# Weight splits one unit later in a gated-branch encoder step on eight Trainium2 cores

## The chip, the cores and the metric

The kernel runs on all 8 NeuronCores of one Trainium2 chip, each core on its own slice of the tokens, with no exchange between them. The metric is the device time in microseconds of the slowest core, the median of several runs. The profile is one execution, shown for its slowest core unless a row says otherwise. Engines are PE (matrix multiplies; PEld is its weight load), DVE (VectorE), ACT (ScalarE), POOL (GpSimd) and SP (SyncE, which only issues DMAs here).

## The reference, cut to what matters

One layer over 2048 prompt frames and 64 sample frames, 1024 channels: an input projection of 10240 columns, four branches that mix tokens, gates, a projection of each branch, a merge, an output projection, a norm and a residual.

```python
h = rmsnorm(x, g_pre[l])
proj = h @ w_in[l]
(a_u, a_v, a_z, b_a, b_b, b_z, c_x, c_z, d_b, d_c, d_x, d_z,
 gate_logits) = jnp.split(proj, SPLITS, axis=-1)
v_n = layernorm(a_v, ln_v_g[l], ln_v_b[l])
out_a = gmlp_spatial(a_u, v_n, w_s[l], b_s[l]) * jax.nn.silu(a_z)
glu = b_a * jax.nn.sigmoid(b_b)
...
out_b = jax.nn.silu(layernorm(cb, ln_b_g[l], ln_b_b[l])) * jax.nn.silu(b_z)
...
merged = gates[:, :, 0] * (out_a @ w_branch[l, 0])
merged = merged + gates[:, :, 1] * (out_b @ w_branch[l, 1])
...
y = merged @ w_out[l]
x = x + rmsnorm(y, g_post[l])
```

## The kernel before

Each core holds 264 own tokens (and a halo of earlier ones) with the channels on the partitions. All weights pass through once: the list `UNITS` cuts them into 104 units of 128 x 1024 values (512 KB), numbered 0 to 103 in the order in which PE uses them. The names are the pieces of the projection: `BB` and `BA` are the conformer branch (units 0 to 7), `V` is the value part of the gMLP branch (8 to 11), `CX` and `CZ` the pooling branch (12 to 19), `AU` and `AZ` the rest of gMLP (20 to 27), then gates `G` and branch projections `BR` of the first two phases with the short convolution `DC DX DB DZ` between them, more gates, `BZ` (87 to 90), gate unit 91, `BR` of the last phase (92 to 95) and the output projection `O` (96 to 103).

PE multiplies in a short format, so each unit is split in two: a high part, which is the rounded weight, and a low part, which is what the rounding lost. The activations are split in the same way, and three products of parts are summed, 24 matmuls for a unit (16 wider ones for a `V` unit). The path of one unit's weights is:

- SP, `load` (line 398, issue at L402): the DMA of unit u into slot u % 7 of the ring `w_raw`, as soon as PE has finished unit u - 7 (`acc_done`). The low parts are written over the raw weights in the same ring, so this wait can't be earlier.
- ACT, `high` (line 527, copy at L533): waits for the landing, writes `w_hi`.
- DVE, `low` (line 668, subtraction at L672): waits for the high part, writes `w_lo`.
- PE waits for the low part of a unit before its first matmul (L1096 for most units, L1114 and L1132 for `V`).

Units up to 8 are split by hand-placed calls. For the others every engine walks the same list of units, and ACT and DVE put the split of a later unit in front of their work on the current one:

```python
if READY <= u + HI_AHEAD < NU:        # ACT, L594
    high(u + HI_AHEAD)
if READY <= u + LO_AHEAD < NU:        # DVE, L837
    low(u + LO_AHEAD)
```

After that ACT and DVE do what the current unit's result needs, and mostly wait for PE's result first. So the split stands in each engine's queue ahead of a wait for PE, and the constants say how many units ahead. Since these queues run in order, a split that waits for its DMA also holds what is behind it.

Three places of the program are spoken of below. In the first, DVE scales the results of `BB` and `BA` (`scale_first`, L700), ACT takes a sigmoid (L539) and DVE multiplies (`glu`, L706). In the second, the `CX`/`CZ` units, DVE forms window sums (L728 to L739) and normalised values (L892), and waits once for POOL, which masks the mixing weights (L495). In the third, the `BZ` units, ACT takes a sigmoid (L539), DVE multiplies twice (L718, L931, into `res`), ACT rounds the result (`split_high`, L550, into `out_hi`), POOL subtracts (`split_low`, L455, into `out_lo`), and the first panel of unit 92 (`BR`, 3, 0) needs all four rounded channels, one behind the other. In ACT's queue `split_high` of a `BZ` unit stands behind the `high` of the next step.

Of the kernel before, what the change touches and what calls it, by code (L numbers as in the profile page):

```python
# [178 lines left out]


SLOTS = 7
HI_AHEAD, LO_AHEAD = 5, 4

READY = 9

# [1137 lines left out]
```

## Time and profile before

| what | value |
|---|---|
| median of 3 runs | 343.01 us (342.84 to 344.08) |
| the profiled execution's own time | 343.97 us |
| its span on the slowest core, core 3 | 342.2 us |
| spans of the 8 cores | 339.7 to 342.2 us |
| PE busy | 328.1 us (96%) |
| DVE busy | 269.4 us (79%) |
| ACT busy | 203.5 us (59%) |
| POOL busy | 117.1 us (34%) |
| chain that ended last, PE's part | 91% |

The span counts from the first to the last instruction of a core; the execution's own time holds some 1.8 us around it. Matmuls overlap each other, so the start of one and the start of the next say more than their durations. The digits over 40 slices show PE at nine tenths or more from the fifth slice almost to the end.

### The profile page before, as it was taken

What the parts mean: (1) busy time and instruction counts of PE and PEld (TensorE: products, weight loads), DVE (VectorE), ACT (ScalarE), POOL (GpSimd) and SP (SyncE); (2) the same over time, 40 slices, a digit from 0 to 9 for tenths busy, and PEclk for the clock granted to TensorE, in tenths of its full rate; (3) what the DMA queues carried; (4) which work ended last, traced back from release to release, by engine and by line L of the source; (5) the groups of instructions that cost most, each with busy time, mean ns of one, the idle gap of its engine ahead of it and who ended that gap; (6) DMA issues with size and microseconds to landing.
All of it is one profiled execution on the core that took longest, in us unless ns stands there. A gap on an engine that the chain in (4) does not pass through costs nothing.

```text
span 342.2 us, 6805 instructions; the slowest of 8 cores (339.7 to 342.2 us)
## 1 busy us (share of the span) xinstructions
PE 328.1 (96%) x2572; PEld 321.8 (94%) x2572; DVE 269.4 (79%) x399; ACT 203.5 (59%) x359; POOL 117.1 (34%) x122
## 2 busy tenths in 40 slices
PE   7699999999999999999999999999999999899990
PEld 7699879999999999999999999999999999899990
DVE  2779998689987987689999999988887558696534
ACT  3766465345544777757766788678864566453210
POOL 0013223624425999805357693000000103254003
PEclk9899999999999999999999999999999999999996
DMA  7999975545445666555555565655665655453003
GB/s 165 309 309 243 291 211 165 182 152 179 125 144 165 194 189 186 187 180 188 175 178 174 182 197 188 176 182 185 184 184 178 189 163 182 148 183 125 2 0 126
DMA packets 17663, 60.46 MB, mean 177 GB/s; under 512 B 1952, under 2 KB 3232, under 8 KB 17632
## 3 DMA queue, kind: packets, MB, share of 16 engines
q1 hardware_dynamic: 17200, 59.64, 56.9%
q8 instruction: 20, 0.33, 0.4%
q10 hardware_dynamic: 432, 0.41, 0.4%
q14 instruction: 11, 0.09, 0.1%
HBM read 58.63 MB, written 1.40 MB: 175 GB/s over the span
## 4 chain that ended last, share of the span: by engine, by line
PE 91%; DMA 4%; DVE 2%; POOL 1%; ACT 0%; issue 0%; DVEq 0%; SPq 0%; ACTq 0%
PE acc L1096 84%; PE acc L1114 3%; DMA xa<-in_first_t 2%; DMA w_raw<-in_w_all 1%; PE acc L1077 1%; PE acc L1128 1%; PE acc L1132 1%; PE acc L1059 0%; POOL out_lo L455 0%; PE acc L1066 0%; ACT w_hi L533 0%; DVE yg L1007 0%; DVE xg_lo L785 0%; DVE xa L1011 0%; POOL r_col L441 0%
## 5 line engine op out<-in xcount | busy, mean ns | idle before, releaser
L1096 PE MATMUL acc<-h_hi,w_hi 128*128 128x264 f32 (+2 forms) x544 | 155.3, 286 | 0.0
L1096 PE MATMUL acc<-h_lo,w_hi 128*128 128x264 f32 (+2 forms) x544 | 154.0, 283 | 0.0
L1096 PE MATMUL acc<-h_hi,w_lo 128*128 128x264 f32 (+2 forms) x544 | 153.5, 282 | 0.0
L672 DVE TENSOR_TENSOR w_lo<-w_raw,w_hi 128x1024 fp32r<-128x1024 f32 x102 | 130.4, 1284 | 11.9 <-ACT w_hi L533 4.1
L533 ACT ACTIVATE w_hi<-w_raw 128x1024 fp32r<-128x1024 f32 x102 | 107.4, 1055 | 49.9 <-DMA w_raw<-in_w_all 48.5
L1096 PEld LDWEIGHTS acc<-h_hi,w_hi 128*128 128x128 f32 x544 | 102.0, 187 | 0.4
L1096 PEld LDWEIGHTS acc<-h_lo,w_hi 128*128 128x128 f32 x544 | 102.1, 188 | 0.1
L1096 PEld LDWEIGHTS acc<-h_hi,w_lo 128*128 128x128 f32 x544 | 102.1, 188 | 0.0
L561 ACT ACTIVATE xa<-glu,col 128x200 f32<-128x200 f32 x120 | 45.4, 450 | 1.3
L455 POOL TENSOR_TENSOR out_lo<-res,out_hi 128x264 fp32r<-128x264 f32 x16 | 19.3, 1208 | 61.1 <-ACT out_hi L550 61.1
L441 POOL TENSOR_TENSOR r_col<-r_in,nhalf 88x3 f32<-88x3 f32 (+1 forms) x3 | 2.7, 908 | 106.6 <-DVEq L685 85.8
L1096 PE MATMUL acc<-out_hi,w_hi 128*128 128x264 f32 x128 | 36.3, 283 | 1.1 <-POOL out_lo L455 1.1
L1096 PE MATMUL acc<-out_hi,w_lo 128*128 128x264 f32 x128 | 36.3, 284 | 0.0
L1096 PE MATMUL acc<-out_lo,w_hi 128*128 128x264 f32 x128 | 36.2, 282 | 0.0
L479 POOL TENSOR_TENSOR conv_b<-conv_b,prod_b 128x256 f32<-128x256 f32 x30 | 31.6, 1055 | 4.3
L759 DVE TENSOR_TENSOR acc<-acc,xa 128x800 f32<-128x800 f32 x29 | 28.8, 993 | 4.0 <-ACT xa L561 3.0
L469 POOL TENSOR_TENSOR prod_b<-glu,col 128x256 f32<-128x256 f32 x30 | 28.7, 958 | 0.2 <-issue 0.2
L1096 PEld LDWEIGHTS acc<-out_hi,w_hi 128*128 128x128 f32 x128 | 24.0, 188 | 1.3 <-POOL out_lo L455 1.3
L1096 PEld LDWEIGHTS acc<-out_lo,w_hi 128*128 128x128 f32 x128 | 24.0, 188 | 0.0
L1096 PEld LDWEIGHTS acc<-out_hi,w_lo 128*128 128x128 f32 x128 | 24.0, 187 | 0.0
L1096 PE MATMUL acc<-xg_hi,w_hi 128*128 128x294 f32 x64 | 20.6, 322 | 3.1 <-DVE w_lo L788 3.1
L1096 PE MATMUL acc<-xg_hi,w_lo 128*128 128x294 f32 x64 | 19.8, 309 | 0.0
(144 smaller groups left out, 438.5 us busy)
## 6 DMA issues: line engine op xcount, KB each, us to landing
w_raw<-in_w_all SPq DMA_DIRECT2D x102, 512.0 KB, 4.1
xa<-in_first_t SPq DMA_DIRECT2D x3, 577.0 KB, 9.1
ws<-in_ws_t SPq DMA_DIRECT2D x1, 912.0 KB, 8.6
xa<-in_first_t SPq DMA_DIRECT2D x2, 288.5 KB, 3.5
bsx<-in_bs_rows SPq DMA_DIRECT2D x1, 528.0 KB, 8.5
lnv<-in_lnv_rows SPq DMA_DIRECT2D x1, 512.0 KB, 14.4
out_y_t<-xa SPq DMA_DIRECT2D x3, 132.0 KB, 2.6
out_y_t<-xa ACTq DMA_DIRECT2D x3, 132.0 KB, 2.5
```

What stands on the lines that cost most here:

```text
L455: pool.tensor_tensor(lo[:, c, :], src, f(hi)[:, c, :], ALU.subtract).then_inc(res_lo_done, 1)
L469: return pool.tensor_tensor(out, glu[:, :, at:at + SB], taps_w[:, :, t:t + 1].to_broadcast([P, CT, SB]), ALU.mult)
L479: pool.tensor_tensor(conv_b[:, :, :], conv_b[:, :, :], prod_b[:, t % 3, :, :], ALU.add)
L533: act.activation(w_hi[s][:, :], w_raw[s][:, :], ACT.Copy).then_inc(w_hi_done, 1)
L561: ins = act.activation(tap[:, t % 2, c, :], glu[:, c, t:t + SA], ACT.Copy, scale=c1("conv_w", c * CK + t))
L672: dve.tensor_tensor(w_lo[s][:, :], w_raw[s][:, :], f(w_hi[s]), ALU.subtract).then_inc(w_lo_done, 1)
L759: dve.tensor_tensor(dst, conv_ps, tap[:, t % 2, :, :], ALU.add).then_inc(tap_used, 1)
L1077: ins = pe.matmul(out[:, a:b], v_n[0:m, t, head], ws[0:m, c, at_:at_ + b - a], start=(n == 0), stop=(n == 2))
L1096: ins = pe.matmul(bank(key, n), wt[s][:, wk], part[:, k, c0:c0 + n], start=(k == 0 and m == 0), stop=(k == nk - 1 and m == 2))
L1114: ins = pe.matmul(bank(key, WB), part[:, 2 * r + kk, cols_], wt[s][:, wk], start=(r == 0 and kk == 0 and m == 0), stop=(last and kk == 1 a ...
L1128: pe.matmul(bank(key, WB)[0:DEC, :], h_chunk[:, k, 0:DEC], w_lo[s][:, wk], start=False, stop=False)
L1132: ins = pe.matmul(bank(key, WB), h_chunk[:, k, :], w_hi[s][:, wk], start=(k == 0), stop=(k == KT - 1))
```

## The change

Both distances are shortened by one unit.

```diff
--- before.py
+++ after.py
@@ -179,7 +179,7 @@
 
 
 SLOTS = 7
-HI_AHEAD, LO_AHEAD = 5, 4
+HI_AHEAD, LO_AHEAD = 4, 3
 
 READY = 9
 
```

No instruction is added or removed, and the queues of PE, POOL and SP stay as they are. In the queues of ACT and DVE every split from unit 9 on moves behind the work of one more unit. In the listings a slot shows as `w_raw_54` to `w_raw_60` for slots 0 to 6, so unit 9 is `w_raw_56`, unit 95 `w_raw_58` and unit 96 `w_raw_59`.

DVE's queue in the stretch of the first results, as a difference:

```order
 L706 TENSOR_TENSOR glu<-scaled,sig 128x230
 L706 TENSOR_TENSOR glu<-scaled,sig 128x64
-L700 TENSOR_TENSOR scaled<-acc,x_sum 128x294
-L672 TENSOR_TENSOR w_lo<-w_raw_56,w_hi 128x1024
-L700 TENSOR_TENSOR scaled<-acc,x_sum 128x294
+L700 TENSOR_TENSOR scaled<-acc,x_sum 128x294 x2
 L706 TENSOR_TENSOR glu<-scaled,sig 128x230
 L706 TENSOR_TENSOR glu<-scaled,sig 128x64
-L672 TENSOR_TENSOR w_lo<-w_raw_57,w_hi 128x1024
+L672 TENSOR_TENSOR w_lo<-w_raw_56,w_hi 128x1024
```

The low part of unit 9 moves from between two scalings to behind the second scaling and a pair of products.

DVE's queue in the first `CX` and `CZ` units (12 to 14), as a difference:

```order
-L672 TENSOR_TENSOR w_lo<-w_raw_57,w_hi 128x1024
+L672 TENSOR_TENSOR w_lo<-w_raw_56,w_hi 128x1024
 L718 TENSOR_TENSOR c_gate<-acc,sig 128x264
 L892 SCALAR_TENSOR_TENSOR v_n<-v_n,v_rstd,lnv 128x512 x2
 L892 SCALAR_TENSOR_TENSOR v_n<-v_n,v_rstd,lnv 64x512
-L672 TENSOR_TENSOR w_lo<-w_raw_58,w_hi 128x1024
+L672 TENSOR_TENSOR w_lo<-w_raw_57,w_hi 128x1024
 L728 TENSOR_TENSOR win_84<-cx 128x293
```

Each place holds the split of the unit before: where 17 (`w_raw_57`) stood there is now 16, and where 18 stood there is 17.

ACT's queue from `BZ` 3 (unit 90) to the next gate, before:

```order
L533 ACTIVATE w_hi<-w_raw_58 128x1024
L550 ACTIVATE out_hi_71<-res 128x264
L539 ACTIVATE sig<-acc 128x264
L533 ACTIVATE w_hi<-w_raw_59 128x1024
L550 ACTIVATE out_hi_71<-res 128x264
L632 ACTIVATE gate_94<-acc,col 128x264
```

and now:

```order
L533 ACTIVATE w_hi<-w_raw_57 128x1024
L550 ACTIVATE out_hi_71<-res 128x264
L539 ACTIVATE sig<-acc 128x264
L533 ACTIVATE w_hi<-w_raw_58 128x1024
L550 ACTIVATE out_hi_71<-res 128x264
L632 ACTIVATE gate_94<-acc,col 128x264
```

Ahead of the last rounding of `BZ` there stood the high part of unit 96, and now that of unit 95.

## Rows read from the trace of the kernel before

**Rows 1.** The spans and granted clocks of the cores, core 1 among them.

```profile
core 1: 340.1 us, clock 0.988
```

**Rows 2.** The page's groups on PE: count, busy us, mean ns, idle before, releaser.

```profile
L1096 PE MATMUL acc<-h_hi,w_hi 128*128 128x264 f32 (+2 forms) x544 | 155.3, 286 | 0.0
...
L1096 PE MATMUL acc<-out_hi,w_hi 128*128 128x264 f32 x128 | 36.3, 283 | 1.1 <-POOL out_lo L455 1.1
```

**Rows 3.** Timeline of PE at unit 92: start, us, instruction, idle before.

```profile
295.16 0.28 PE L1096 MATMUL acc<-out_hi,w_lo 128*128 128x264 f32 x1
296.57 0.39 PE L1096 MATMUL acc<-out_hi,w_hi 128*128 128x264 f32 x1 [1.13 <-POOL out_lo L455]
```

**Rows 4.** Timeline of ACT on core 3 at `BZ` 3 and after.

```profile
290.49 1.06 ACT L533 ACTIVATE w_hi<-w_raw 128x1024 fp32r<-128x1024 f32 x1 [1.32 <-DMA w_raw<-in_w_all]
...
293.60 1.06 ACT L533 ACTIVATE w_hi<-w_raw 128x1024 fp32r<-128x1024 f32 x1 [1.46 <-DMA w_raw<-in_w_all]
294.57 0.40 ACT L550 ACTIVATE out_hi<-res 128x264 fp32r<-128x264 f32 x1
```

**Rows 5.** Timelines of DVE and POOL on core 3, the same place.

```profile
292.81 0.43 DVE L931 TENSOR_TENSOR res<-ln_y,t_right 128x264 f32<-128x264 f32 x1
...
295.05 1.47 POOL L455 TENSOR_TENSOR out_lo<-res,out_hi 128x264 fp32r<-128x264 f32 x1 [2.35 <-ACT out_hi L550]
```

**Rows 6.** Timelines of ACT and POOL on core 1, the same place.

```profile
292.90 0.43 ACT L550 ACTIVATE out_hi<-res 128x264 fp32r<-128x264 f32 x1
...
293.41 1.40 POOL L455 TENSOR_TENSOR out_lo<-res,out_hi 128x264 fp32r<-128x264 f32 x1 [0.95 <-ACT out_hi L550]
```

**Rows 7.** Timeline of PE: first matmuls of units 9, 10, 16, 17, 18, 20.

```profile
43.32 0.39 PE L1114 MATMUL acc<-w_hi,h_hi 128*128 128x512 f32 x1
...
46.99 0.39 PE L1114 MATMUL acc<-w_hi,h_hi 128*128 128x512 f32 x1
...
66.28 0.29 PE L1096 MATMUL acc<-h_hi,w_hi 128*128 128x280 f32 x1
...
69.76 0.28 PE L1096 MATMUL acc<-h_hi,w_hi 128*128 128x264 f32 x1
...
72.64 0.29 PE L1096 MATMUL acc<-h_hi,w_hi 128*128 128x280 f32 x1
...
78.95 0.28 PE L1096 MATMUL acc<-h_hi,w_hi 128*128 128x264 f32 x1
```

**Rows 8.** Timeline of DVE in the `BB`/`BA` units; L672 is unit 9, then unit 10.

```profile
41.44 1.22 DVE L672 TENSOR_TENSOR w_lo<-w_raw,w_hi 128x1024 fp32r<-128x1024 f32 x1
42.58 0.46 DVE L700 TENSOR_TENSOR scaled<-acc,x_sum 128x294 f32<-128x294 f32 x1
43.17 0.53 DVE L706 TENSOR_TENSOR glu<-scaled,sig 128x230 f32<-128x230 f32 x2
43.82 1.23 DVE L672 TENSOR_TENSOR w_lo<-w_raw,w_hi 128x1024 fp32r<-128x1024 f32 x1
```

**Rows 9.** Timeline of ACT there; L533 is units 10 and 11.

```profile
41.33 0.45 ACT L539 ACTIVATE sig<-scaled 128x294 f32<-128x294 f32 x1 [0.45 <-DVE scaled L700]
41.69 1.99 ACT L533 ACTIVATE w_hi<-w_raw 128x1024 fp32r<-128x1024 f32 x2
```

**Rows 10.** Timeline of DVE in `CX`/`CZ`: low parts of units 17, 18, 19, 21.

```profile
65.14 1.22 DVE L672 TENSOR_TENSOR w_lo<-w_raw,w_hi 128x1024 fp32r<-128x1024 f32 x1
...
69.05 1.23 DVE L672 TENSOR_TENSOR w_lo<-w_raw,w_hi 128x1024 fp32r<-128x1024 f32 x1
...
72.01 1.22 DVE L672 TENSOR_TENSOR w_lo<-w_raw,w_hi 128x1024 fp32r<-128x1024 f32 x1
...
77.46 1.22 DVE L672 TENSOR_TENSOR w_lo<-w_raw,w_hi 128x1024 fp32r<-128x1024 f32 x1
```

**Rows 11.** Timelines of DVE (two low parts in a row) and POOL in the `AU`/`AZ` units.

```profile
92.04 2.93 DVE L672 TENSOR_TENSOR w_lo<-w_raw,w_hi 128x1024 fp32r<-128x1024 f32 x2
...
92.47 1.41 POOL L455 TENSOR_TENSOR out_lo<-res,out_hi 128x264 fp32r<-128x264 f32 x1 [1.29 <-ACT out_hi L550]
```

## The prediction, made before the changed kernel was run

> **What bounds the kernel now.** I read the page first. Its groups on PE show no idle time ahead of the large group of projections, and one idle of 1.1 us in the whole steady part, ahead of a branch projection and ended by POOL [rows 2]. PE is the bound, and the chain of the page says the same. So the change matters only where PE comes to wait, or stops waiting.
>
> Then I read PE's timeline for the one stall. The starts are 295.16 and 296.57 us [rows 3], where neighbours in a panel are 0.12 us apart, so 1.29 us are lost. It is the first panel of unit 92, which needs the last rounded channel of `BZ`. What held that channel up stands in ACT's timeline. DVE had the result at 292.81 + 0.43 = 293.24 [rows 5], but ACT's queue had the high part of unit 96 ahead of the rounding, and that waited for its DMA until 293.60, so the rounding began at 294.57 [rows 4] and POOL's subtraction ran from 295.05 to 296.52 [rows 5]. The high part of unit 95, one step ahead, had waited for its own DMA too, until 290.49 [rows 4]. On core 1 no DMA was late there: ACT rounded at 292.90, POOL was done at 294.81 [rows 6], and its span is 340.1 us [rows 1] against 342.2.
>
> Last I set each low part's end against the first matmul of its unit. From unit 21 to the end of the list the smallest distance is that of unit 21, whose low part ended at 77.46 + 1.22 = 78.68 [rows 10]: 4.6 us, more than the 2.9 us that one unit keeps PE. Close ones are only units 9 and 10, and 16 to 20 [rows 7, 8, 10].
>
> **The change part by part.** The loads do not move: a load waits for PE's unit u - 7, and neither constant is in that wait. Every split from 9 on takes the place of the split one unit younger, in both queues, so I read the new time of a low part off the row of its successor. The work counts are the same; the sum is of stalls that come and of one that goes.
>
> *Unit 9.* Its high part now stands behind the sigmoid of `BB` 2, at the place of unit 10's: 41.69 to 42.74 [rows 9] (the two copies there take 1.99 us together). DVE is free for it a little earlier: the scaling takes the place at 41.44, the products follow 0.59 us later and what is behind them 0.65 us after that, at 42.68, by the distances in [rows 8]. So the high part decides. The low part runs from 42.77 to 43.99 and a matmul can start some 0.06 us later, at 44.05, where it started at 43.32 [rows 7]: **0.73 us** lost.
>
> *Unit 10.* Its low part then comes after one more scaling, at about 43.9 + 0.6 = 44.5, and ends at 45.7; the matmul that wants it is at 46.99 + 0.73 = 47.7. Nothing is lost. Units 11 to 15 have more room, since DVE runs four of them in a row before it waits for the last `V` unit. That wait is on PE, so from there DVE, and POOL with the mask, are 0.73 us late as well.
>
> *Units 16 to 18.* Here DVE works without a pause, every place 0.73 us later than in [rows 10]. Unit 16 is ready at 65.14 + 0.73 + 1.22 = 67.09; PE wants it at 66.28 + 0.73 = 67.01 [rows 7]. With the 0.06 us that is **0.14 us**, and PE is 0.87 late. Unit 17 is ready at 69.05 + 0.73 + 1.23 = 71.01, wanted at 69.76 + 0.87 = 70.63: **0.44 us**, PE 1.31 late. Unit 18 is ready at 72.01 + 0.73 + 1.22 = 73.96, wanted at 72.64 + 1.31 = 73.95: **0.07 us**, PE 1.38 late. Unit 20 is ready at 77.46 + 0.73 + 1.22 = 79.41, wanted at 78.95 + 1.38 = 80.33, so it is in time by 0.9 us, and unit 19 by more. Every unit behind that keeps over 1 us.
>
> *Unit 92.* ACT now has the high part of unit 95 ahead of the last rounding, and that of unit 94 ahead of the sigmoid. Unit 95 landed at 290.49 [rows 4], before the sigmoid even starts, so neither waits. The sigmoid comes right behind PE, DVE's result at about 293.0, the high part ends at 292.95, the rounding runs to about 293.4, and POOL takes 1.40 to 1.47 us as in [rows 5, 6]: done at 294.9 to 295.0. PE wants it at 295.16 + 0.12 = 295.28. That is the picture of core 1, and **1.29 us** come back.
>
> *Covers.* The high parts cost nothing elsewhere because each still ends before the low part's new place. From unit 21 on, what covers the later split is the stock of 4.6 us and more; if that were gone, each unit would lose its difference, as unit 17 does. The last low part now comes a step later too, with 7 us to spare, and the closing chain has no split in it.
>
> The sum: 0.73 + 0.14 + 0.44 + 0.07 - 1.29 = +0.09 us. The profiled execution's span of 342.2 becomes 342.3. Its own time of 343.97 is 0.96 over the median of the runs shown, which I take as scatter, and set the 0.1 us on the median: **343.1 us**. On core 1 there is no late stall to win back, so it should go from 340.1 to about 341.5, and the eight cores should lie closer together than before.
>
> Bounds: the early losses are at least 0, if DVE finds time I don't see, and 1.38 + 1.65 with collisions (below). The late gain is between 0 and 1.29. I take the worked values, since each stands on rows at the same place with the same instructions.
>
> A rule bears on the late gain. One of POOL's subtractions began inside the first of two low parts of DVE and took 1.41 us, from 92.47 to 93.88, while that low part, begun at 92.04, ran to 93.26; and the two low parts took 2.93 us together where 2 x 1.22 would be 2.44 [rows 11]. So POOL was held to the first one's end, went next for 0.62 us, and held the second by 0.49 us. The Trainium skill says in "SBUF — State Buffer", § Who interferes with whom, that a DVE instruction with two SBUF inputs and a GpSimd instruction that reads SBUF exclude each other, and that the loser fully blocks; the trace agrees. If order of issue counted literally, DVE's second low part could go first again, which gives a rival.
>
> **The rivals.** About 0.5%, 1.7 us, is what a measurement of this kernel can tell from no change.
>
> *A. The late stall stays* (0.10). The high part of 95 may land late, as 96 did. It must land before about 292.8, and it landed at 290.49 here, which speaks against. Then only the early 1.38 us counts: 344.4 us, same.
>
> *B. POOL loses to two low parts in a row* (0.06). In the changed order the low parts of 94 and 95 can follow each other while POOL waits. If the second went first, POOL would end near 293.1 + 2 x 1.23 + 0.65 = 296.2, and 0.9 of the 1.29 us stay lost: 344.0 us. Against it, POOL went in between in [rows 11].
>
> *C. The early stalls don't come* (0.08), because ACT or DVE is less tightly tied than I read. Then the late gain stands alone: 341.7 us. The place of unit 9 speaks against it, since PE had only 43.32 - 42.66 = 0.66 us of room there.
>
> *D. It ends slower* (0.08). DVE is without a pause from 64 to 75 us, and PE has no room there any more, so whatever delays DVE goes to the end in full. The price of one collision with POOL is 0.49 us [rows 11]. The shift could turn three or four of them onto the low parts of 16 to 20; four cost up to 1.65 us with a little more each, which gives 343.1 + 1.65 = 344.8 us. It decides from the fourth on. Against it, POOL is shifted by the same 0.73 us as DVE, so the pairing should stay.
>
> *E. The constants do nothing here* (0.04): if the ring's size ruled when splits are made, times would stay at 343.0 us. The queues do change, so this needs all stalls to be hidden.
>
> **How the numbers follow.** Forecast 0.64, A 0.10, B 0.06, C 0.08, D 0.08, E 0.04. Faster by over 0.5% (below 341.3) needs C and 0.4 us of luck: 0.03. Slower (above 344.7) is D and a little of A: 0.09. The rest, 0.88, is the same. The range goes from C's 341.7, drawn in by 0.1 since some of C may fall outside, to 344.6, which holds A and B and leaves D out: 341.8 to 344.6.
>
> **What would show it.** Right: PE idle of about 0.7 us ahead of unit 9 near 44 us, ended by DVE's L672, and of 0.1 to 0.5 us ahead of units 16 to 18; no idle ahead of the branch projections; POOL's last `out_lo` before 296.6; core 1 longer by over 1 us while core 3 stays. Wrong: an idle on POOL's `out_lo` of 0.5 us or more, stalls ahead of units beyond 20, a granted clock below that of before in the middle of the span, or early stalls together under 0.7 or over 2.2 us.

## The result, and the profile after

| what | before | after |
|---|---|---|
| median of 22 runs each, alternating | 343.76 us | 345.13 us |
| ratio, with its 95% interval | | 1.0049 (1.0036 to 1.0063) |
| the profiled execution's own time | 343.97 us | 344.81 us |
| spans of the 8 cores in it | 339.7 to 342.2 us | 341.2 to 343.0 us |
| mean core span, over the executions that a ratio uses | 340.2 us (those beside the experiments below) | 342.5 us (those of the first row) |

The change is slower by 0.5%, which is 0.0049 x 343.0 = 1.7 us over the first median, where +0.1 us was forecast, and 345.13 lies above the range. The first median, of three runs, was 0.75 us below that of all 22, so the ratio is the fairer measure of the change. In a few executions of each kernel a whole die ran at a lower clock; the ratio leaves them out.

To see where the time went I took from the trace, for each core, the start of PE's first weight load of several units, and subtracted. These are sums in us, not rows of a view:

| stretch, by unit | before | after | difference |
|---|---|---|---|
| 4 to 12 | 28.61 to 28.68 | 29.44 to 29.70 | +0.83 |
| 12 to 22 | 32.13 | 32.86 to 32.96 | +0.80 |
| 22 to 40, 40 to 92 | 56.02, 151.87 | the same | 0 |
| 92 to 93 | 2.91 on three cores, 3.97 to 4.70 on five | 2.91 on all | 0 or -1.06 to -1.79 |
| 93 to 96 | 8.72 to 8.74 | 8.72 | 0 |
| 96 to 98 | 5.83 to 5.85, on core 3 6.03 | 6.35 to 6.61 | +0.5 to +0.75 |

Three things happened: a loss of 1.63 us before unit 22 (1.38 was forecast), the late stall gone (forecast), and a stall in the first units of the output projection that no term of the sum held.

**The early stalls.** PE's timeline on core 3 of the kernel after, with the columns of [rows 7]:

```profile
43.80 0.50 PE L1114 MATMUL acc<-w_hi,h_hi 128*128 128x512 f32 x1 [0.53 <-DVE w_lo L672]
44.14 0.40 PE L1114 MATMUL acc<-w_lo,h_hi 128*128 128x512 f32 x1
...
67.03 0.40 PE L1096 MATMUL acc<-h_hi,w_hi 128*128 128x280 f32 x1
...
70.93 0.39 PE L1096 MATMUL acc<-h_hi,w_hi 128*128 128x264 f32 x1 [0.15 <-DVE w_lo L672]
...
73.92 0.37 PE L1096 MATMUL acc<-h_hi,w_hi 128*128 128x280 f32 x1
```

The rows are the first matmuls of units 9, 16, 17 and 18. This execution reached unit 4 0.25 us earlier than that of before (25.15 against 25.40), so 0.25 is added to compare: unit 9 at 44.05, as worked out. The releaser is DVE's low part, which waits for ACT's high part, as the timelines of both say:

```profile
42.53 1.23 DVE L672 TENSOR_TENSOR w_lo<-w_raw,w_hi 128x1024 fp32r<-128x1024 f32 x1 [0.19 <-ACT w_hi L533]
...
65.76 1.22 DVE L672 TENSOR_TENSOR w_lo<-w_raw,w_hi 128x1024 fp32r<-128x1024 f32 x1
...
69.65 1.23 DVE L672 TENSOR_TENSOR w_lo<-w_raw,w_hi 128x1024 fp32r<-128x1024 f32 x1
...
72.62 1.22 DVE L672 TENSOR_TENSOR w_lo<-w_raw,w_hi 128x1024 fp32r<-128x1024 f32 x1
```

```profile
41.45 1.99 ACT L533 ACTIVATE w_hi<-w_raw 128x1024 fp32r<-128x1024 f32 x2
```

Low part 9 ends at 42.53 + 1.23 = 43.76, with the 0.25 at 44.01 (43.99 was worked out). With the same 0.25 low parts 16, 17 and 18 stand 0.85 to 0.87 us behind the places of [rows 10], where 0.73 was worked out, and PE starts 0.05 to 0.08 us behind the end of each.

Unit 10 cost PE nothing, but its low part came otherwise than worked out: DVE's and POOL's timelines on core 3 of after, and then of before:

```profile
44.26 2.16 DVE L672 TENSOR_TENSOR w_lo<-w_raw,w_hi 128x1024 fp32r<-128x1024 f32 x1
44.03 1.30 POOL L489 TENSOR_TENSOR poolw_lo<-poolw,poolw_hi 128x512 fp32r<-128x512 f32 x1 [7.95 <-ACT poolw_hi L604]
```

```profile
43.82 1.23 DVE L672 TENSOR_TENSOR w_lo<-w_raw,w_hi 128x1024 fp32r<-128x1024 f32 x1
44.28 1.93 POOL L489 TENSOR_TENSOR poolw_lo<-poolw,poolw_hi 128x512 fp32r<-128x512 f32 x1 [7.96 <-ACT poolw_hi L604]
```

In the kernel before, the low part started first and POOL was held; now POOL starts first and holds DVE for 0.93 us. The low part ended at 46.42 and, with the 0.25, at 46.67, where 45.7 was worked out. PE wanted it at 47.61, 1.2 us later, so nothing was lost here. The same turn of order comes again near the end, where PE has no such room.

**The late place.** ACT's and POOL's timelines on core 3, the same place as [rows 4, 5]:

```profile
292.86 0.39 ACT L539 ACTIVATE sig<-acc 128x264 f32<-128x264 f32 x1 [0.39 <-PE acc L1096]
293.15 1.05 ACT L533 ACTIVATE w_hi<-w_raw 128x1024 fp32r<-128x1024 f32 x1
...
294.39 0.42 ACT L550 ACTIVATE out_hi<-res 128x264 fp32r<-128x264 f32 x1 [0.19 <-DVE res L931]
```

```profile
294.89 1.40 POOL L455 TENSOR_TENSOR out_lo<-res,out_hi 128x264 fp32r<-128x264 f32 x1 [0.94 <-ACT out_hi L550]
```

The high part ahead of the rounding has no DMA wait, and the rounding waits for DVE alone. DVE's timeline has two low parts in a row here, with POOL's subtraction begun inside them:

```profile
294.45 2.92 DVE L672 TENSOR_TENSOR w_lo<-w_raw,w_hi 128x1024 fp32r<-128x1024 f32 x2
```

The timeline is 1.4 us later than that of before here, so the rounding at 294.39 answers to 293.0, not 294.57. On the page the idle time ahead of ACT's high parts (behind the last bar, with what ended most of it) was this before, and this after:

```profile
L533 ACT ACTIVATE w_hi<-w_raw 128x1024 fp32r<-128x1024 f32 x102 | 107.4, 1055 | 49.9 <-DMA w_raw<-in_w_all 48.5
```

```profile
L533 ACT ACTIVATE w_hi<-w_raw 128x1024 fp32r<-128x1024 f32 x102 | 106.1, 1051 | 7.0 <-issue 4.6
```

**The new stall.** PE, DVE, ACT and POOL on core 3 of after, around the output projection (`merged` is the sum of the branches, which ACT rounds to `mg_hi` and POOL subtracts to `mg_lo`):

```profile
312.00 0.28 PE L1096 MATMUL acc<-mg_hi,w_lo 128*128 128x264 f32 x1
...
312.59 0.39 PE L1096 MATMUL acc<-mg_hi,w_hi 128*128 128x264 f32 x1 [0.30 <-POOL mg_lo L455]
```

```profile
303.33 1.60 DVE L672 TENSOR_TENSOR w_lo<-w_raw,w_hi 128x1024 fp32r<-128x1024 f32 x1
...
306.83 1.60 DVE L672 TENSOR_TENSOR w_lo<-w_raw,w_hi 128x1024 fp32r<-128x1024 f32 x1
...
310.33 1.60 DVE L672 TENSOR_TENSOR w_lo<-w_raw,w_hi 128x1024 fp32r<-128x1024 f32 x1
```

```profile
302.37 0.42 ACT L550 ACTIVATE mg_hi<-merged 128x264 fp32r<-128x264 f32 x1 [0.58 <-DVE merged L947]
303.27 0.42 ACT L550 ACTIVATE mg_hi<-merged 128x264 fp32r<-128x264 f32 x1 [0.47 <-DVE merged L947]
```

```profile
302.87 2.67 POOL L455 TENSOR_TENSOR mg_lo<-merged,mg_hi 128x264 fp32r<-128x264 f32 x2 [0.83 <-ACT mg_hi L550]
306.37 2.68 POOL L455 TENSOR_TENSOR mg_lo<-merged,mg_hi 128x264 fp32r<-128x264 f32 x2 [0.82 <-ACT mg_hi L550]
```

POOL starts the first of two subtractions at 302.87, DVE's low part comes at 303.33 and takes 1.60 us where it takes 1.23 alone. It ends at 304.93, and POOL's second subtraction, held by it in turn, ends 0.61 us behind that, at 305.54. The low parts stand 3.50 us apart, while PE takes 2.91 us for a unit, so DVE and POOL fall 0.6 us further behind with each unit, and one panel of unit 96 finds the low part of the merged values missing. The same place on core 1 of the kernel before (DVE, ACT, POOL), where PE didn't stall:

```profile
301.47 1.23 DVE L672 TENSOR_TENSOR w_lo<-w_raw,w_hi 128x1024 fp32r<-128x1024 f32 x1
...
304.61 1.23 DVE L672 TENSOR_TENSOR w_lo<-w_raw,w_hi 128x1024 fp32r<-128x1024 f32 x1
```

```profile
303.54 1.06 ACT L533 ACTIVATE w_hi<-w_raw 128x1024 fp32r<-128x1024 f32 x1 [1.35 <-DMA w_raw<-in_w_all]
304.50 0.72 ACT L550 ACTIVATE mg_hi<-merged 128x264 fp32r<-128x264 f32 x2
```

```profile
301.95 2.26 POOL L455 TENSOR_TENSOR mg_lo<-merged,mg_hi 128x264 fp32r<-128x264 f32 x2 [0.87 <-ACT mg_hi L550]
```

There the high part waits for its DMA, the roundings behind it in ACT's queue come as a pair (0.72 us), and POOL becomes ready inside DVE's low part. The low part, first to start, keeps its 1.23 us, and the step is 3.14 us. By these rows, the DMA wait that the change removed had kept POOL from starting just ahead of DVE's low part; an experiment below tests it.

### The profile page after: what moved, and what is told of

It reads as the page before. It is cut to its first block, busy times and chain, and to the rows that moved or that the text cites. A ratio compares the mean times of both kernels' runs of the same rounds, so it can differ in the third digit from the quotient of the medians.

```text
span 343.0 us, 6805 instructions; the slowest of 8 cores (341.2 to 343.0 us)
## 1 busy us (share of the span) xinstructions
PE 329.2 (96%) x2572; PEld 322.1 (94%) x2572; DVE 270.7 (79%) x399; ACT 201.6 (59%) x359; POOL 118.8 (35%) x122
## 4 chain that ended last, share of the span: by engine, by line
PE 72%; DVE 8%; issue 5%; POOL 4%; DMA 3%; DVEq 3%; ACT 3%; SPq 0%; POOLq 0%; ACTq 0%
PE acc L1096 70%; DMA xa<-in_first_t 3%; DVE w_lo L672 3%; DVEq L945 2%; POOL ws L495 2%; PE acc L1077 1%; ACT w_hi L533 1%; DVE xs L820 1%; POOL mg_lo L455 1%; ACT x_sq L573 1%; DVE scaled L700 1%; DVE x_sq L792 1%; DVE merged L947 1%; POOL r_col L441 1%; SPq L406 0%
## 5 line engine op out<-in xcount | busy, mean ns | idle before, releaser
L672 DVE TENSOR_TENSOR w_lo<-w_raw,w_hi 128x1024 fp32r<-128x1024 f32 x102 | 131.8, 1300 | 10.4 <-ACT w_hi L533 3.0
L533 ACT ACTIVATE w_hi<-w_raw 128x1024 fp32r<-128x1024 f32 x102 | 106.1, 1051 | 7.0 <-issue 4.6
L455 POOL TENSOR_TENSOR out_lo<-res,out_hi 128x264 fp32r<-128x264 f32 x16 | 20.0, 1247 | 60.4 <-ACT out_hi L550 60.4
L539 ACT ACTIVATE sig<-acc,col 128x264 f32<-128x264 f32 x24 | 11.3, 472 | 16.9 <-PE acc L1096 16.9
```

Of the source, the lines that this page charges most:

```text
L455: pool.tensor_tensor(lo[:, c, :], src, f(hi)[:, c, :], ALU.subtract).then_inc(res_lo_done, 1)
L533: act.activation(w_hi[s][:, :], w_raw[s][:, :], ACT.Copy).then_inc(w_hi_done, 1)
L539: return act.activation(sig[:, SIG[key] % SIGS, 0:n], src, ACT.Sigmoid, bias=bias)
L672: dve.tensor_tensor(w_lo[s][:, :], w_raw[s][:, :], f(w_hi[s]), ALU.subtract).then_inc(w_lo_done, 1)
```

## The experiments

All kernels but the original two replace the constants by functions of the unit, so that the distance can be chosen by place. With constant functions this is the changed kernel again:

```diff
-HI_AHEAD, LO_AHEAD = 4, 3
+hi_ahead, lo_ahead = (lambda v: 4), (lambda v: 3)
-            if READY <= u + HI_AHEAD < NU:
-                high(u + HI_AHEAD)
+            for v in [v for v in range(READY, NU) if v - hi_ahead(v) == u]:
+                high(v)
-            if READY <= u + LO_AHEAD < NU:
-                low(u + LO_AHEAD)
+            for v in [v for v in range(READY, NU) if v - lo_ahead(v) == u]:
+                low(v)
```

Ratios are to the kernel before, run beside each on the same chip (12 or 13 runs of each new kernel, unless said otherwise), with the 95% interval. The theory going in: the early part costs 1.6 us on every core, the late part gives back a stall that is rare, and costs 0.5 us at the output. The rival: the early stalls are mostly hidden, and the output stall, or something else, carries the loss.

### The two parts alone

```diff
+hi_ahead, lo_ahead = (lambda v: 4 if v < 40 else 5), (lambda v: 3 if v < 40 else 4)   # early part
+hi_ahead, lo_ahead = (lambda v: 5 if v < 40 else 4), (lambda v: 4 if v < 40 else 3)   # late part
```

Early part alone:

> Distances 4 and 3 for units below 40 only, 5 and 4 from 40 on. Theory 1 (two separate places): DVE's low parts of units 9 and 16 to 18 come late, 1.6 us on every core, and the last part of the program is as before, with PE's stall on out_lo at unit 92 wherever a weight's DMA lands late, and no stall at the output projection. Ratio to before 1.004 to 1.006. Theory 2 (the cost is made late, by the new collisions of POOL and DVE near 305 us): early losses as well in the profile, but ratio below 1.002.

Late part alone:

> Distances 5 and 4 for units below 40, 4 and 3 from 40 on. Theory 1: no early loss, no stall on out_lo at unit 92, and a new stall of 0.4 to 0.7 us inside the first output panel, since POOL's subtractions of merged now run against DVE's low parts, which take 1.6 us there in place of 1.23. Ratio 0.998 to 1.001. Theory 2: ratio 1.003 or more.

Early: ratio 1.0040 (1.0014 to 1.0065). Units 4 to 12 and 12 to 22 take 29.5 and 32.9 us on all cores, and 96 to 98 the old 5.83. Late: 0.9987 (0.9967 to 1.0006). Units 4 to 9, 9 to 12 and 12 to 22 take the old 17.70, 10.96 and 32.13 us, 92 to 93 takes 2.91 and 96 to 98 takes 6.36 on every core. Within these intervals the early part alone carries the loss; the late part alone takes away one stall and adds another, and comes out even.

### High and low parts alone

```diff
+hi_ahead, lo_ahead = (lambda v: 4), (lambda v: 4)   # high parts later alone
+hi_ahead, lo_ahead = (lambda v: 5), (lambda v: 3)   # low parts later alone
```

High parts later alone:

> Distance of the high parts 4, that of the low parts stays 4. Theory 1: the late stall on out_lo goes, since ACT no longer waits for a DMA ahead of the rounding; DVE now waits for a high part of the same step, so some low parts come later, but the places of the low parts in DVE's queue are those of before and early losses stay under 0.5 us. Ratio 0.998 to 1.002. If instead the high parts are what made the changed kernel slower: 1.003 or more.

Low parts later alone:

> Distance of the low parts 3, that of the high parts stays 5. Theory 1: the early losses come from the low parts' places, 1.2 to 1.6 us; the stall on out_lo at unit 92 stays as before; no new stall in the output panel, since ACT's roundings are still held by the high part's DMA and POOL's subtractions stay out of DVE's way. Ratio 1.003 to 1.006. If the high parts made it slower: ratio under 1.002.

High alone: 1.0026 (1.0005 to 1.0048), low alone 1.0033 (1.0011 to 1.0056). For the high parts this is outside what was expected. Their kernel loses the same 0.83 us from unit 4 to 12, since the low part, though it stands early in DVE's queue, waits for ACT (timeline of DVE, core 3):

```profile
42.45 1.23 DVE L672 TENSOR_TENSOR w_lo<-w_raw,w_hi 128x1024 fp32r<-128x1024 f32 x1 [1.46 <-ACT w_hi L533]
```

So either half of the change is enough to stall unit 9. Units 12 to 22 took 32.50 us with the high parts and 32.94 with the low parts moved; that loss is mostly the low parts'. The late stall was on no core of either; with the low parts alone moved, where the high parts stand as before, it had been expected. At the output the order matters: 6.79 with the high parts moved (PE's timeline shows one idle of 0.69 us on POOL's `mg_lo`), 5.83 on seven cores and 6.35 on one with the low parts moved. On that one, core 7, ACT waited 2.13 us for a DMA at 300.13 and rounded in pairs, and POOL's pair then started just ahead of DVE's sum of `merged`, which took 0.98 us instead of 0.44. That fits the same kind of collision, with another victim; no run tests it.

### Unit 9 alone at its old distance

```diff
+hi_ahead, lo_ahead = (lambda v: 5 if v < 10 else 4), (lambda v: 4 if v < 10 else 3)
```

> The changed kernel with unit 9 alone at the old distances. If the early losses are two separate ones (unit 9, and the CX/CZ stretch where DVE goes without a pause), the 0.9 us at unit 9 go and 0.8 us at units 16 to 18 stay, ratio 1.001 to 1.004. If the second is a consequence of the first, it goes as well, and if it only takes what the first left, it grows to 1.5 us.

There is no ratio for this kernel, and its times are read stretch by stretch. On cores 0 and 1 PE's granted clock was 0.88 from 25 to 43 us and 1.00 from 43 to 86 us. So the 17.89 us from unit 4 to 9 can't be compared closely with the old 17.70, though PE's timeline has no idle time there. The later stretches can: 9 to 12 took 10.96 us, and 12 to 22 again 32.94. So the losses ahead of units 16 to 18 don't come from the one at unit 9: with unit 9 at its old distance they came in full. In the prediction the 0.73 us stands on both sides, in when unit 16 is ready and in when PE wants it, and falls out; this kernel bears that out. What counts is the distance of units 16 to 18 themselves.

### The masks moved out of the way

Ahead of units 16 to 18 DVE had waited once, for about 2.4 us, for POOL's four mask multiplies, which stand ahead of POOL's `CX` addition (timeline of DVE, core 3 of after):

```profile
64.47 0.47 DVE L728 TENSOR_TENSOR win<-cx 128x293 f32<-128x293 f32 x1 [2.43 <-POOL cx L500]
```

They were moved behind POOL's first `CX` addition:

```diff
                 inverse_root("V", v_rstd[:, :], v_in[:, :])
-                pool.wait_ge(const_loaded, 16 * len(CONSTS))
-                pool.wait_ge(ws_loaded, 16)
-                for c in range(CT):
-                    pool.tensor_tensor(ws[:, c, :], ws[:, c, :], mask[:, :], ALU.mult).then_inc(mask_done, 1)
...
                 pool.tensor_tensor(cx[:, i, to], cx[:, i, to], halo_c[:, i, :], ALU.add).then_inc(cx_ready, 1)
+                if i == 0:
+                    pool.wait_ge(const_loaded, 16 * len(CONSTS))
+                    pool.wait_ge(ws_loaded, 16)
+                    for c in range(CT):
+                        pool.tensor_tensor(ws[:, c, :], ws[:, c, :], mask[:, :], ALU.mult).then_inc(mask_done, 1)
```

> The changed kernel with POOL's four maskings of the mixing weights moved behind its work for CX 0. DVE then does not idle 2.4 us for POOL before its first window sums. If that idle is what makes DVE late at units 16 to 18, their 0.8 us go and unit 9's 0.9 us stay: the stretch from unit 12 to 22 takes 32.1 us on PE as before, not 32.9, and the ratio is 1.001 to 1.004. Rival (DVE is late by its own work alone): the stretch stays at 32.9 us.

Ratio 1.0027 (1.0009 to 1.0046); 12 to 22 took 32.65 us, so 0.3 of the 0.8 us came back. DVE's wait is gone, but its window sums now run against the multiplies (timelines of DVE and POOL, core 7):

```profile
61.04 2.06 DVE L673 TENSOR_TENSOR w_lo<-w_raw,w_hi 128x1024 fp32r<-128x1024 f32 x1
...
63.02 1.43 DVE L729 TENSOR_TENSOR win<-cx 128x293 f32<-128x293 f32 x1
...
64.53 0.97 DVE L736 TENSOR_TENSOR res<-win,col 128x16 f32<-128x16 f32 x1
```

```profile
59.71 5.77 POOL L501 TENSOR_TENSOR ws<-ws,mask 128x456 f32<-128x456 f32 x4
```

The two take 0.47 and 0.18 us where POOL is quiet. Neither theory of this experiment holds alone: the wait was part of why DVE is behind, and the collisions that replaced it take most of that back.

### Is it the collision at the output?

First ACT's roundings of the merged values were held until DVE's low part of the same step was done, in the changed kernel and in the late part alone:

```diff
-                split_high(item)
+                (act.wait_ge(w_lo_done, u + 3 - HALVED + 1) if item[0] == "merged" else None); split_high(item)
```

> The changed kernel, and ACT's roundings of merged in the last branch phase wait until DVE's low part of the same step is done, as a late DMA used to make them. Collision theory: DVE's low parts near 302 to 308 us take 1.23 us again in place of 1.60, and PE's stall in the first output panel goes, 0.5 us on every core; all the rest stays as in the changed kernel. Ratio 1.002 to 1.005. Rival (the stall comes from DVE's low parts standing one unit later, not from POOL): the stall stays or grows, as the roundings come later than before; ratio 1.005 or more.

> Distances 5 and 4 below unit 40, 4 and 3 from there, with the same hold. Collision theory: neither the early losses, nor the stall on out_lo at unit 92, nor that in the output panel; ratio 0.995 to 0.999, the best of all. Rival: the output panel's stall stays at 0.5 us and the ratio is that of e2_late, 0.999, or above.

Neither has a ratio. In the second, cores 0 and 1 had a granted clock of 1.00 from 280 to 320 us, and 96 to 98 took 7.43 us there, 1.07 more than without the hold. Three of DVE's low parts are still 1.60 us long. ACT's timeline on core 0 says why:

```profile
308.13 0.74 ACT L550 ACTIVATE mg_hi<-merged 128x264 fp32r<-128x264 f32 x2 [1.82 <-DVE w_lo L672]
```

The roundings now start behind the low part, and POOL's pair lands on the next one, later. The remedy failed; the collision was moved, not avoided. What the kernel before had was not a later rounding but a paired one, so next the first rounding of each pair was made to wait only for the second result:

```diff
-                split_high(item)
+                (act.wait_ge(res_ready, SPLIT[item] + 2) if item[0] == "merged" and item[1] % 2 == 0 else None); split_high(item)
```

On the changed kernel:

> The changed kernel, and ACT rounds the two merged channels of a branch unit only when both are there (the first three units of the last phase). POOL's subtractions then come behind the start of DVE's low part, not ahead of it. If the collision is what delays DVE there: low parts near 302 to 308 us take 1.23 us in place of 1.60, three times 0.37 us, and PE's 0.5 us in the first output panel go; ratio to before 1.002 to 1.004, under that of the changed kernel in the same call's terms by 0.0015. Rival (any later rounding costs PE more, as the first hold did, whose panel lost 1.6 us): the loss in the output panel stays at 0.5 us or grows.

Ratio 1.0030 (1.0011 to 1.0049). On all cores 96 to 98 is back at 5.83 us, and the other stretches stayed as in the changed kernel, but for 0.75 us more from unit 4 to 9 on core 3, where PE idled 0.68 us at 35.90 for the low part of one of the hand-placed units, which the change doesn't touch. DVE's timeline on core 3, and POOL's:

```profile
300.36 1.23 DVE L672 TENSOR_TENSOR w_lo<-w_raw,w_hi 128x1024 fp32r<-128x1024 f32 x1
...
303.50 1.23 DVE L672 TENSOR_TENSOR w_lo<-w_raw,w_hi 128x1024 fp32r<-128x1024 f32 x1
...
306.64 1.23 DVE L672 TENSOR_TENSOR w_lo<-w_raw,w_hi 128x1024 fp32r<-128x1024 f32 x1
```

```profile
303.94 2.31 POOL L455 TENSOR_TENSOR mg_lo<-merged,mg_hi 128x264 fp32r<-128x264 f32 x2 [0.82 <-ACT mg_hi L550]
```

The low parts are 1.23 us long and 3.14 us apart again, as in the kernel before. A wait was added, on the engine that feeds the stalled one, and the stall went. That shows the collision as the cause of the stall at the output in the changed kernel; the low parts stand at the new distance here too, so the distance alone is not the cause. The ratio alone, whose interval overlaps that of the changed kernel, would not show it.

The late part alone with the pairing, which should have neither stall:

> Old distances below unit 40, new ones from there, with the paired rounding. If both readings hold (early losses from the low parts' places, late loss from the collision), nothing of either is left and no DMA wait stands ahead of a rounding: the slowest core is near 340.5 us, ratio 0.995 to 0.999, below the 0.9987 of the same kernel without the pairing. Rival: no better than that one.

Median 342.49 us, ratio 0.9980 (0.9967 to 0.9993): it beats the kernel before, if by little, and its interval lies below that of the changed kernel. It overlaps those of the late part without the pairing (0.9987) and of the pairing without the late part (0.9992, below), so the times don't say which of the two gives the gain. Every stretch is at its shortest on every core (92 to 93 at 2.91, 96 to 98 at 5.83).

### What the late stall was

The old distances with the pairing, and then with ACT's high part put behind the last rounding of `BZ` in that one step:

```diff
-            for v in [v for v in range(READY, NU) if v - hi_ahead(v) == u]:
+            for v in [v for v in range(READY, NU) if v - hi_ahead(v) == u and u != AT["BZ", 0, 3] + 1]:
                 high(v)
             if u and UNITS[u - 1][0] in AT_ONCE:
                 for item in SPLITS[u - 1]:
                     split_high(item)
+            high(u + hi_ahead(u)) if u == AT["BZ", 0, 3] + 1 else None
```

The first:

> The kernel before with the paired rounding alone. No early loss; the loss of 0.5 us in the output panel, which before has on a core where the weights land early, is gone on all cores; the stall on out_lo at unit 92 stays where a DMA is late. Ratio 0.998 to 1.0005, mean core span 0 to 0.2 us under before's.

The second:

> The same, and in the step behind BZ 3 ACT rounds the branch's last channel first and splits unit 96 after. If the late stall is the DMA wait ahead of that rounding, it is gone or under 0.3 us on every core, PE goes from unit 92 to 93 in 2.91 us, and the ratio is 0.996 to 0.999, as good as the mixed distances with pairing (0.998). If the stall has another cause, some core still shows 1 us or more there.

Without the swap 0.9992 (0.9977 to 1.0007), with it 0.9989 (0.9975 to 1.0004). Times don't tell them apart. The trace does: without it cores 1 and 6 took 3.95 and 3.92 us from 92 to 93; with it six cores took 2.91 and the other two, cores 3 and 5, 3.06 and 3.00. On these two the loads were late as on most stalled cores of the other kernels: ACT waited 1.33 and 1.34 us for the DMA of unit 95. If they would have stalled like those, which only the likeness says, the wait for unit 96 ahead of the rounding makes most of the stall.

But the loss didn't vanish on cores 3 and 5. There 96 to 98 took 6.61 and 6.33 us instead of 5.83, with one idle of PE on POOL's `mg_lo` (timelines of PE and DVE, core 3):

```profile
308.47 0.39 PE L1097 MATMUL acc<-mg_hi,w_hi 128*128 128x264 f32 x1 [0.28 <-POOL mg_lo L455]
301.82 1.59 DVE L673 TENSOR_TENSOR w_lo<-w_raw,w_hi 128x1024 fp32r<-128x1024 f32 x1
```

The roundings came in pairs, but late, and POOL's pair was again ahead of DVE's low part. PE, no longer held at unit 92, met the late loads at unit 96.

How often does the late stall come? The kernel before was profiled again, and shows it on cores 0 and 7:

> The kernel before. If the late stall of the first profile was unlucky, at most two of the eight cores have it, the cores' mean span is near 340.2 and the slowest near 341.2. If it is usual, four or more have it and the slowest is near 342.

```profile
296.11 0.39 PE L1096 MATMUL acc<-out_hi,w_hi 128*128 128x264 f32 x1 [1.21 <-POOL out_lo L455]
```

That is core 0, whose span is 341.2 us where core 3, at 338.8, has none. Over the five profiled executions at full clock with the high parts at the old distance around unit 92 and no swap (before, before again, early part alone, low parts alone, pairing alone) the stall is on 5, 2, 1, 0 and 2 of 8 cores, 10 of 40. Each time it costs the core 0.9 to 1.8 us, 1.2 in the mean. On eight of the ten, ACT waited 0.8 to 1.5 us for the DMA of unit 95 and then 1.0 to 1.5 us for that of unit 96. On the other two (core 5 of before, core 0 here) it waited 2.98 and 2.76 us for unit 95 and not at all for unit 96, so the swap would not have helped them. The shorter distance removes both waits.

## Why the prediction was wrong, step by step

- **Unit 9, 0.73 us: right**, in place, releaser and size. That the high part alone suffices, as the working said, is shown by the kernel that moved only high parts.
- **Units 10 to 15, nothing: right in size.** The collision of unit 10's low part with POOL (0.93 us, above) was not in the working, and was covered by PE's room there. It is the first sign of what cost time at the output.
- **Units 16 to 18, 0.65 us: right in place and nearly in size** (0.80 us up to unit 22; the whole early sum is 1.63 us against 1.38). What was short is the restart: 44.14 - 43.80 = 0.34 us to the second matmul of unit 9, where neighbours of that form stand about 0.23 apart, and first matmuls of 0.37 to 0.50 us. Some 0.1 us comes on top of a wait: unit 9's 0.73 became 0.83 by unit 12, and DVE, which follows PE, was later by as much.
- **Unit 92, -1.29 us: right on the core it was read from, wrong as a term of the sum.** The step that failed is the one that took the 1.29 us in full and set the resulting 0.1 us on the median. The profiled execution was 0.96 us over the median; I took that as scatter, when a stall on 5 of 8 cores was the likely reason for much of it. A typical execution of before had it on one or two cores in eight, so the median had little to win back. "On core 1 there is no late stall to win back" was the same fact seen and not used: three cores had none.
- **"From unit 21 on ... the stock of 4.6 us": right for the low parts, and not the question.** No low part came late there. But ACT's DMA waits, 48.5 us of them on the page, also set when ACT's roundings came, and so on which side of DVE's low part POOL started. No term held that. It cost 0.5 to 0.75 us. This is the second step that failed.
- **Rival D** had the mechanism (low parts that run against POOL, the loss going to the end in full) and a price of 0.49 us each, where 0.37 was measured at the output. Its sum doesn't come out: four at 0.49 are 1.96 us, not 1.65. It looked at 64 to 75 us alone, and its argument against, that POOL shifts with DVE, holds there. At 302 to 310 us ACT stood between them and had its own wait.
- **Rival B did not happen.** The two low parts took 2.92 us together on core 3, with POOL's subtraction begun 0.44 us into them and done in 1.40 us: POOL went in between, as in [rows 11]. A, C and E are out too: the late stall is gone on every core, the early ones are there on every core.
- **Core 1** went from 340.1 to 341.2 us and not 341.5, but it reached unit 4 at 24.12 us, 1.2 earlier than before. From unit 4 on it lost 2.3 us. The cores lie closer together, 1.8 us apart instead of 2.5.

Between the forecast of +0.1 us and the 1.7 of the ratio lie about 1.0 us of the late gain, which a typical core didn't have to win, 0.5 or more at the output, and 0.25 of restarts.

The sum with what was measured, for one core: 1.63 early, 0.5 to 0.75 at the output, less 1.2 x 10/40 = 0.3 for the late stall, is 1.8 to 2.1 us. The ratio says 1.7 and the mean core spans 2.3, but these compare executions that didn't run side by side. What makes up the rest isn't settled; the time from unit 98 to the end was 0.2 us longer in the profiled execution of after, and I didn't trace that. Why the loads of a few cores land late, so that the stall falls on these, is open as well.

## What to carry to other kernels

A stall read from one execution is a term only as often as it occurs: look whether the other cores show it, and compare the profiled time with the median before calling the difference scatter. When a change takes a wait out of an in-order queue, ask what stood behind that wait and what it will now run against, even where every consumer has time to spare. And a distance between preparing and using data can be cut where the preparing engine is ahead, and not where it works without a pause: here the cut at the late units alone, with the roundings paired, gave 0.2%, where the same cut everywhere cost 0.5%.

## What the runs showed of the hardware

- DVE's low part (128x1024, two inputs in SBUF) takes 1.23 us alone. Started inside a POOL subtraction of 128x264 it took 1.60, inside one of 128x512 2.16 us (at 44.26 us, core 3 of after). Started first, it keeps 1.23 us, and POOL's subtraction of 128x264 takes 1.40 us (at 294.89), where it takes 0.76 us when POOL starts first (at 299.06, core 3 of after). The one that starts second pays, for what is left of the first, and the engine that pays can be the one that has no time. The Trainium skill says in "SBUF — State Buffer", § Who interferes with whom, that such a pair contends and that the contention is "an exclusive lock". The trace agrees to within some 0.15 us: at 44.26 us POOL had 1.07 us left, and DVE lost 0.93.
- Where POOL waits and DVE has its next low part queued, POOL went first each time that the rows show it (two low parts in 2.93 us at 92.04 before, and in 2.92 us at 294.45 after).
- PE, stopped by a wait, lost some 0.1 us more than the wait itself: 0.34 us to the second matmul where about 0.23 is usual.
- In one execution of one kernel the same load was late on some cores and not on others: in that of before, ACT waited for unit 96's for 1.46 us on core 3 and not at all on core 1. And a late landing could help: the 1.35 us that ACT waited for a DMA at 303.54 on core 1 of before is what paired the roundings. A later one could hurt in the same place, as on core 7 with the low parts moved.
